# Recurrent stage of a two-block model: the group norm's variance sum moved behind the value products, the inverse's first turning moved in front of the mean

**Profiler page.** How to read it: one execution, slowest core, us unless ns; L and a number is a source line. 1 busy time by engine, 2 the same in 40 slices (tenths; PEclk the granted TensorE clock), 3 DMA queues, 4 the chain that set the end, 5 groups by cost and what they waited for, 6 DMA issues and landing times.

```text
span 2075.5 us, 40444 instructions
## 1 busy us (share of the span) xinstructions
PE 1993.0 (96%) x16936; PEld 1576.8 (76%) x16936; DVE 1011.9 (49%) x1763; ACT 784.4 (38%) x1298; POOL 899.2 (43%) x724
## 2 busy tenths in 40 slices
PE   6989999999999999998999999999999999999997
PEld 5866667877788888886777777767787888888886
DVE  6343553232731221668778867786514366322312
ACT  4456664223432232444334334333234234322321
POOL 5333465444454544555233233323243454545542
PEclk9999999999999999999999999999999999999998
DMA  8420013522433232231111111111132332223231
GB/s 332 182 80 13 12 51 112 185 100 91 151 103 101 93 101 94 91 138 48 38 45 51 48 35 50 48 38 39 52 132 76 132 102 92 94 100 96 97 99 64
DMA packets 53059, 187.16 MB, mean 90 GB/s; under 512 B 6032, under 2 KB 7184, under 8 KB 52624
## 3 DMA queue, kind: packets, MB, share of 16 engines
q1 hardware_dynamic: 49104, 174.49, 24.6%
q10 hardware_dynamic: 3776, 10.09, 1.3%
HBM read 178.27 MB, written 6.29 MB: 89 GB/s over the span
## 4 chain that ended last, share of the span: by engine, by line
PE 90%; DVE 5%; ACT 2%; issue 2%; POOL 1%; DMA 0%; DVEq 0%; SPq 0%; ACTq 0%
PE psum L915 24%; PE psum L917 22%; PE psum L916 22%; PE psum L1381 2%; PE psum L1061 2%; PE psum L1082 1%; PE psum L1067 1%; PE psum L1373 1%; PE psum L1357 1%; PE psum L1321 1%; PE psum L1345 1%; PE psum L1100 1%; POOL wlo L791 1%; PE psum L1387 1%; PE psum L1311 1%
## 5 line engine op out<-in xcount | busy, mean ns | idle before, releaser
L791 POOL TENSOR_TENSOR wlo<-raw,whi 128x512 fp32r<-128x512 f32 x524 | 715.8, 1388 | 982.4 <-ACT whi L1513 982.4
L915 PE MATMUL psum<-ah,whi 128*128 128x512 f32 x1256 | 519.8, 414 | 4.3 <-DVE ah L1953 3.0
L916 PE MATMUL psum<-ah,whi 128*128 128x512 f32 x1256 | 495.5, 394 | 0.0
L917 PE MATMUL psum<-ah,wlo 128*128 128x512 f32 x1256 | 494.5, 394 | 0.0
L1513 ACT ACTIVATE whi<-raw 128x1024 fp32r<-128x1024 f32 x262 | 275.9, 1054 | 323.6 <-PE psum L917 317.2
L915 PEld LDWEIGHTS psum<-ah,whi 128*128 128x128 f32 x1256 | 238.0, 189 | 67.1 <-issue 11.4
L917 PEld LDWEIGHTS psum<-ah,wlo 128*128 128x128 f32 x1256 | 238.7, 190 | 52.7 <-issue 0.2
L916 PEld LDWEIGHTS psum<-ah,whi 128*128 128x128 f32 x1256 | 238.7, 190 | 41.8 <-issue 0.2
L915 PE MATMUL psum<-hidden,whi 128*128 128x512 f32 x536 | 208.7, 389 | 0.0
L917 PE MATMUL psum<-hidden,wlo 128*128 128x512 f32 x536 | 208.5, 389 | 0.0
L916 PE MATMUL psum<-hidden,whi 128*128 128x512 f32 x536 | 208.5, 389 | 0.0
(11 more groups left out here) (379 smaller groups left out, 2823.3 us busy)
## 6 DMA issues: line engine op xcount, KB each, us to landing
raw<-in_w SPq DMA_DIRECT2D x300, 512.0 KB, 3.4
raw_first<-in_w SPq DMA_DIRECT2D x14, 512.0 KB, 9.4
raw_ck<-in_w SPq DMA_DIRECT2D x8, 512.0 KB, 7.3
x<-in_x SPq DMA_DIRECT2D x4, 512.0 KB, 5.6
x_kept<-x ACTq DMA_DIRECT2D x1, 2048.0 KB, 10.3
ao_kept<-ao ACTq DMA_DIRECT2D x8, 256.0 KB, 2.0
aof<-ao_kept ACTq DMA_DIRECT2D x1, 2048.0 KB, 11.0
x<-x_kept ACTq DMA_DIRECT2D x1, 2048.0 KB, 8.1
```

What stands on the lines that cost most here:

```text
L791: pool.tensor_tensor(lo_weight(place(s))[:, c], raw_of(SPLITS[s])[:, c], hi_weight(place(s)).bitcast(F32)[:, c], ALU.subtract).then_inc(lo ...
L915: pe.matmul(dst, wh, h_, start=first, stop=False)
L916: pe.matmul(dst, wh, l_, start=False, stop=False)
L917: return pe.matmul(dst, wl, h_, start=False, stop=last)
```

**Old kernel.**

- time, median of 3 runs (lowest to highest): 2078.32 us (2076.05 to 2080.28)
- profiled execution: its own time, span of its trace: 2077.35 us, 2075.5 us
- mean granted TensorE clock: 0.981 of full speed
- busy share of the span: TensorE, its weight loads, VectorE, ScalarE, GpSimd: 96%, 76%, 49%, 38%, 43%
- chain that ended last: TensorE 90%, VectorE 5%, ScalarE 2%, issue 2%

**Task.**

```python
def frame_step(S, inp):                       # per head, 64 x 64 state
    sa = jnp.einsum('bhvk,bhk->bhv', S, -kk_t)
    S = S * w_t[:, :, None, :] + sa[..., None] * (kk_t * a_t)[:, :, None, :] + v_t[..., None] * k_t[:, :, None, :]
    return S, jnp.einsum('bhvk,bhk->bhv', S, r_t)
...
mu = jnp.mean(o, axis=-1, keepdims=True)      # group norm, over the 64 channels of a head
var = jnp.mean(jnp.square(o - mu), axis=-1, keepdims=True)
o = ((o - mu) * lax.rsqrt(var + GN_EPS)).reshape(...)
o = o * ln_g + ln_b
o = (o + bonus) * g
...
u = glu_in[..., :D_CONV] * jax.nn.sigmoid(glu_in[..., D_CONV:])
u = lax.conv_general_dilated(u, conv_w, ...)  # depthwise, 31 taps, causal
```

**Modification.** Four things in the order of each tile j from 1 on. The first turning `inv(j, 0, 0)` goes in front of the mean `gnm(j-1)`. The variance sum `gnv(j-1)` goes from there to behind the first value products and the second turning. Two of the eight parts of the dense product `glu(j, 0)` are held back from the tile before, not one; the first of them stands behind the mean, the second behind the variance sum. The spread and the end of the group norm (`gnb`, `gnend`) go from level 1 to level 2, the store (`aoput`) from level 2 to level 3. The taps: two and two around "opv" become four behind it, and the first six slots of the levels get 2, 2, 3, 1, 0, 1 instead of 0, 2, 3, 3, 2, 0; so 30 of the 31 taps have a place in the tile, and the last is done in front of the next gated product.

```diff
-TAPS = (0, 2, 3, 3, 2, 0, 2, 2, 4, 0, 2, 2, 0, 2, 0, 3)
+TAPS = (2, 2, 3, 1, 0, 1, 2, 2, 4, 0, 2, 2, 0, 2, 0, 3)
...
-        out += [("mks", j), ("mkx", j, 0), ("mkx", j, 1)]
-        if j:
-            out.append(("gnm", j - 1))
-        out.append(("inv", j, 0, 0))
-        if j:
-            out += [("gnv", j - 1)] + held + [("conv", j, 2)]
-        else:
-            out.append(normed.pop(0))
-        out += [("akv", j, 0), ("akv", j, 1), ("inv", j, 1, 0), ("opv", j)] + ([("conv", j, 2)] if j else [])
+        out += [("mks", j), ("mkx", j, 0), ("mkx", j, 1), ("inv", j, 0, 0)]
+        out += [("gnm", j - 1)] + held[:1] if j else [normed.pop(0)]
+        out += [("akv", j, 0), ("akv", j, 1), ("inv", j, 1, 0)] + ([("gnv", j - 1)] + held[1:] if j else []) + [("opv", j)]
+        out += [("conv", j, 4)] if j else []
         for lv in range(1, LEVELS + 1):
             out += [("ip", j, 0, lv), ("ip", j, 1, lv)]
-            if lv == 1 and j:
+            if lv == 2 and j:
                 out += [("gnb", j - 1), ("gnend", j - 1)]
             out += slot()
             out += [("iy", j, 0, lv), ("iy", j, 1, lv)] + slot()
-            if lv == 2 and j:
+            if lv == 3 and j:
                 out.append(("aoput", j - 1))
...
-        last, held = (last[:-1], last[-1:]) if last else ([("part", f[1], k, k + 1) for f in ahead for k in range(f[2], f[3])], [])
+        last, held = (last[:-2], last[-2:]) if last else ([("part", f[1], k, k + 1) for f in ahead for k in range(f[2], f[3])], [])
```

**Effect.** Run time stayed within half a per cent, up by 0.16%.

The changed kernel takes 2080.94 us (median of 20 runs, 2075.31 to 2087.23); the kernel before, measured beside it, 2077.02 us (20 runs, 2074.69 to 2080.28). The ratio is 1.0016 with a 95% interval of 1.0009 to 1.0022: about 3.3 us slower (the two medians lie 3.9 us apart). The changed kernel's mean granted clock was 0.986 in its shortest run and 0.978 in its longest; the profiled one (2082.2 us, span 2080.4 us) had 0.980.

The account below looks back on a forecast made before the run. TensorE was taken to bound the recurrent stage. Per tile 2.0 + 1.2 us gained and 0.7 + 2.2 given back left about 0.3 us, over seven tiles 2 us faster: 2076 us, range 2064 to 2087.

Parts of the forecast that it names:

- About 2.0 us of waiting per tile goes.: In front of the variance sum: TensorE's wait for ScalarE's square goes, about 2.0 us per tile.
- one turning, two dense parts and the value products, over 3 us: TensorE work put between mean and variance sum, over 3 us by the rows, so the square should be ready.
- Up to 1.2 us of slow-clock work per tile goes with it.: Behind the old stop at the variance sum: up to about 1.2 us of slow-clock work per tile goes.
- Taking a dense part out of the chain of state steps leaves a hole of 0.7 us.: In the state steps: the second-last dense part leaves, the next turning already waits for VectorE; estimated hole 0.7 us.
- TensorE stands idle for some 2 us in front of level 1's second product, since VectorE comes late.: Before the first level's product: VectorE gets the variance about 1 us later, TensorE idles some 2 us.
- the sum: Per tile: 2.0 + 1.2 us gained, 0.7 + 2.2 given back, about 0.3 us; seven tiles, 2 us faster.
- side case: New hole in front of the first level drops the clock as the old did: 1.5 us more per tile, 2087 us.
- if VectorE keeps up, 2.3 us per tile stay: Favourable case: VectorE keeps up, 2.3 us per tile stay gained, and the time is near 2062 us.

**Why the prediction was wrong.**

The forecast was 2076 us, 2 us faster; measured were about 3.3 us slower (ratio 1.0016, 1.0009 to 1.0022; medians 2077.02 and 2080.94 us). The time lay inside the range of 2064 to 2087 us, but the kernel became slower where faster was forecast.

- *"About 2.0 us of waiting per tile goes."* Right. TensorE's stop in front of the variance sum was 13.8 us in seven tiles, 1.97 us each, and is gone. The work named for it was misread: "one turning, two dense parts and the value products, over 3 us" were to stand between the mean and the variance sum, but the changed order has only one dense part there; the other stands behind the variance sum. From the start of that one part to the variance sum TensorE worked for 2.65 us (1153.51 to 1156.16 us), and the square was ready with 0.25 us to spare.
- *"Up to 1.2 us of slow-clock work per tile goes with it."* Right at that place: the value products took 1.15 us instead of 1.97, and the granted clock of the 9.6 us around them rose from 0.86 to 1.00. Filling the old stop with useless transposes, in the kernel before, gave 8.4 us back in the stage, 1.2 us per tile.
- *"Taking a dense part out of the chain of state steps leaves a hole of 0.7 us."* Right: 4.4 us in seven waits, 0.63 us each.
- *"TensorE stands idle for some 2 us in front of level 1's second product, since VectorE comes late."* Right: 16.2 us in seven waits, 2.31 us on the mean (the sum had 2.2). VectorE did the last tap, the gated product and four taps behind the reciprocal, 4.8 us in one piece (1158.41 to 1163.19 us), before it took the level's first product out of PSUM, for which TensorE waited. With two of the four taps moved to later slots the longest wait fell from 2.5 to 0.9 us and the kernel took 2067.14 us; with both dense parts early, so that tap and gated product fell into VectorE's idle time, the waits fell from 16.2 to 10.8 us and the kernel took 2070.59 us. (Beside these the kernel before took 2076.45 us.)
- **The step that failed: the sum booked the slow clock's cost as a gain, and left its return behind the new hole to the side case ("the new hole drops the clock as the old one did: 1.5 us more per tile").** That side case is what happened. Behind the new stop, in the tile where it ends at 1163.76 us, the clock was 0.75 over 6.7 us, and from the start of the second product to the next level's first took 6.36 us instead of 4.95 us with that stop filled: 1.4 us in this tile, 10.4 us over the stage. Filling the new stop with transposes that nothing reads took the changed kernel from 2080.94 to 2073.22 us and its stage from 498.4 to 488.0 us, at a clock of 1.00, though VectorE was not a bit earlier.

Without the clock's gain the sum would have been 2.0 us gained against 0.7 + 2.2 given back, 0.9 us per tile or 6.3 us lost. The waits agree: in the traces they grew by 6.8 us (13.8 to 20.6), and with the stops of both kernels filled, so that the clock stays up, the changed order is 4.6 us longer in the stage (488.0 against 483.4 us) and 5.0 us in the whole kernel (2073.22 against 2068.21 us). With the side case too, the sum would have been 1.2 us per tile lost, some 8 us; the stage in the trace grew by 6.6 us, the 20 runs by 3.3 us. That is less because the waits cost about 5 us and the clock, as the next paragraph shows, no more than before. (One sum does not come out: "if VectorE keeps up, 2.3 us per tile stay" should be 2.5 by the same terms, 2.0 + 1.2 - 0.7.)

The main cause, then: the change did not take a stop away, it exchanged one for others. 13.8 us of waiting for ScalarE's square became 20.6 us of waiting for VectorE (16.2 in front of level 1, 4.4 in the chain of states), and the stretch of half clock followed the stop to its new place, so that the gain of 1.2 us per tile at the old place was lost again. What the clock cost was about the same before and after, going by the medians: filling the stop gained 8.2 us in the kernel before (2076.45 to 2068.21) and 7.7 us in the changed one (2080.94 to 2073.22). In the one profiled execution of each it was 8.4 and 10.4 us, the latter with one tile in which the clock stayed low for longer (0.53 over 6.7 us). So the longer waits, some 5 us, made the kernel slower, and the clock's part seems to change from run to run: the changed kernel's runs spread from 2075.3 us (mean clock 0.986) to 2087.2 us (0.978). Why behind one stop the clock stays low for longer than behind another, the runs do not show.

The Trainium skill, page "TensorE: Matmul & The Clock Gate", section "What's actually happening", says that the throttled clock is the default and that activity releases it. The two filled kernels agree: with work that nobody uses in the stop, the granted clock of the stage rose from 0.98 to 1.00.

**What to carry to other kernels.**

When a wait of a saturated engine is to be filled with work from elsewhere, follow the engine that comes next in the same list: here VectorE, delayed by the variance and loaded with taps, made a stop as long as the one that went. Price a stop of TensorE with the slow clock behind it (here 1.1 to 1.5 us on top of 2.0 to 2.3 us), at its new place as well as its old one. The reordering itself was worth having: with two of the four taps moved to later slots the changed kernel took 2067.14 us, 0.9955 of the kernel before. Extra work put into a stop is a cheap test of how much of its cost is the clock: it shortens no wait, so what it gains is the clock's. Shorter stops did the same here without useless work.

**What the runs showed that was not expected.**

Useless work made both kernels faster, which the prediction did not consider: 112 transposes in the kernel before brought 2068.21 us, 0.9960 of it (0.9945 to 0.9975). In the changed kernel's profile six of the seven stops in front of level 1 (14.6 us together, 2.4 us each) were followed by a stretch at 1.2 GHz, half the clock; the first of the seven, of 1.6 us, was not. In the kernel before, six of seven stops of about 2.0 us were. So a stop of this size did not always bring the clock down. With stops of at most 1.6 us (both dense parts early) or 0.9 us (two taps later) the stage ran at a clock of 1.00. With two taps later TensorE waited as long in the stage as in the kernel before, 15.8 us, only in shorter stops, and the stage was 8.5 us shorter (491.8 to 483.3 us): here the whole gain lay in how the waiting was divided, not in how much of it there was.
